# Expert rows gathered ahead of an older tile's scatter on GpSimd's queue

## The chip, the cores and the metric

The kernel runs on one core of a Trainium2 chip. A core has five engines that run side by side and meet at semaphores: TensorE (PE in the profile; PEld is its weight load), VectorE (DVE), ScalarE (ACT), GpSimd (POOL) and SyncE (SP), and 16 DMA engines that serve the transfers all of them issue. The metric is the device time of one execution in microseconds; lower is better.

## The reference

One layer of an encoder over 1024 rows of width 1024, in float32: chunked band attention beside gated linear attention, a gated merge, an output projection, and a mixture of experts. Only the last part is touched. Each row picks a group and two of its experts, and all 32 experts are applied with gates that are zero elsewhere:

```python
g_top, g_idx = lax.top_k(g_prob, 1)
e_top, e_idx = lax.top_k(e_in_group, TOP_K)
e_w = jax.nn.softmax(e_top, axis=-1) * g_top
...
for e in range(N_EXPERTS):
    a = jax.nn.silu(hf @ w_gate[e]) * (hf @ w_up[e])
    y = y + gates[:, e:e + 1] * (a @ w_down[e])
```

There are 1024 rows with 2 experts each, so 2048 pairs of row and expert, and 32 experts. w_gate and w_up are 1024 x 256, w_down is 256 x 1024.

## The kernel before

Stages run one behind another, with a barrier between them: mixer projections, attention, merge and output projection, router, experts, final sum. The router gives each expert a tile of 128 slots: `slot_id[:, t]` names the row that sits in each slot of tile t, `row_id[:, t]` where its result goes, and an empty slot has an index out of bounds, for which nothing is moved. (Overflow tiles, for an expert with more than 128 rows, are branches that this input doesn't take.)

The expert stage (from L1745) goes through 32 tiles, one for each expert. There are three row buffers `hg[t % 3]`, two result buffers `ys[t % 2]` and four weight sets `wgu[t % 4]` (gate and up) and `wdn[t % 4]` (down). What each engine does in step t:

- PE (`step`, L1937): `first_half(t)`, 24 matmuls of 512 columns with the expert's gate and up weights (L1920); `hidden_transposes(t - 1)` (2 at L1806 out of `av`); `gathered_transposes(t + 1)` (8 at L1806 out of `hg`), which waits until the rows of tile t + 1 have landed and, when done, raises `hgT_psum`: that frees the buffer; `second_half(t - 1)`, matmuls with the down weights (L1812).
- ACT (`step`, L1986): a sigmoid (L1991), a rounded copy of the transposed rows (`high_rows(t + 1)`, L1984), a rounded copy of the weights of tile t + 2 (`high_weights`, L1980), which waits for the landing of these weights.
- DVE (`step`, L2048): `take_hidden` (L2032), `low_rows(t + 1)` (L2027), `swiglu` (L2036, L2038), then `low_weights(t + 2)` (L2021) in two halves with `take_output(t - 1)` (L2046) between them. `take_output` copies the result to `ys`, which raises `ys_ready`; it waits until the scatter two tiles back has left that buffer (`ys_stored`).
- SP (L1825): for each expert from the fifth, gate and up weights when `gu_psum` says that the set's user is through with them, and then down weights, on `y_psum`. Both waits stand in one queue, so the gate and up load of the next expert comes right behind the down load.
- POOL (L1847): `gather(t)`, an indirect DMA of tile t's rows of 4 KB out of `h2_dram` (h_rows in the profile) into `hg[t % 3]`, and `scatter(t)`, an indirect DMA out of `ys[t % 2]` to `y_dram` (y_rows), which waits for `ys_ready` of tile t. GpSimd makes the descriptors itself, one instruction after the other, in the order of the code: a wait in front of one holds back all that stand behind it.

Of the kernel before, what the change touches and what calls it, by code (L numbers as in the profile page):

```python
# [50 lines left out]
NG, EPG, NE = 4, 8, 32  # L51
# [18 lines left out]
def layer_kernel(nc, x, g1, wv, wqk, wlr, wd, wout, qg, kg, bog, gup, gbias, relx, g2p, wr, br,  # L70
# [9 lines left out]
    with ExitStack() as top:  # L80
# [9 lines left out]
        def apart(eng):  # L90

            eng.sem_inc(ticks, 1)
# [114 lines left out]
        with ExitStack() as st:  # L207
# [22 lines left out]
            with nc.Block() as block:  # L230
                @block.sync
                def _(sp):
                    for dst, src in ((g1_sb[:], g1), (qg_sb[:, 0:A_PAIRS], qg), (kg_sb[:, 0:A_PAIRS], kg),
                                     (bog_sb[:], bog)):
                        sp.dma_start(dst, src).then_inc(load_small, 16)
                    for t in range(2):
                        sp.dma_start(xin[t][:], x_t[t]).then_inc(x_in[t], 16)
                    for n in range(2):
                        ks = slice(n * KD // 2, (n + 1) * KD // 2)
                        sp.dma_start(wv_raw[0][:, ks, :], wv[:, ks, 0:HALF]).then_inc(wraw_in[n], 16)  # L240
                    for t in range(2, T):

                        sp.wait_ge(hn_ready, t - 1)
                        sp.dma_start(xin[t % 2][:], x_t[t]).then_inc(x_in[t % 2], 16)
                        if t == 3:
                            sp.dma_start(wv_raw[1][:], wv[:, :, HALF:2 * HALF]).then_inc(wraw_in[2], 16)

                    sp.wait_ge(hT_psum, T)
                    sp.dma_start(w0_raw[:], wqk[0]).then_inc(w_in[0], 16)

                    sp.wait_ge(v_psum, T)
                    sp.dma_start(wv_raw[0][:], wv[:, :, 2 * HALF:3 * HALF]).then_inc(wraw_in[3], 16)
                    for g, kept in ((1, vb), (2, rs)):
                        for t in range(T):
                            sp.wait_ge(v_taken, g * T + t + 1)
                            sp.dma_start(y_t[t][:, (g - 1) * HALF:g * HALF], kept[:, t, :]).then_inc(spilled, 16)
# [1488 lines left out]
        with ExitStack() as st:  # L1745
# [44 lines left out]
            def over_tiles(eng, over, tile, o=0):  # L1790

                if o < MAX_OVER:
                    with eng.If(over > o):
                        tile(o)
                        over_tiles(eng, over, tile, o + 1)
# [27 lines left out]
            with nc.Block() as block:  # L1823
# [22 lines left out]
                @block.gpsimd  # L1846
                def _(pool):  # L1847

                    def gather(t):
                        nc.gpsimd.indirect_dma_start(  # L1850
                            hg[t % 3][:], None, h2_dram,
                            bass.IndirectOffsetOnAxis(ap=slot_id[:, t:t + 1].bitcast(U32), axis=0),
                            bounds_check=SEQ - 1, oob_is_err=False).then_inc(hg_in[t % 3], 16)

                    def scatter(t):
                        pool.wait_ge(ys_ready, t + 2)
                        nc.gpsimd.indirect_dma_start(  # L1857
                            y_dram, bass.IndirectOffsetOnAxis(ap=row_id[:, t:t + 1].bitcast(U32), axis=0), ys[t % 2][:],
                            None, bounds_check=2 * SEQ - 1, oob_is_err=False).then_inc(ys_stored[t % 2], 16)

                    def scatter_over(t, u, ready, n, stored):

                        nc.gpsimd.tensor_copy(idy[u][:], row_id[:, bass.ds(t, 1)]).then_inc(ready, 1)
                        pool.wait_ge(ready, n)
                        apart(pool)
                        nc.gpsimd.indirect_dma_start(
                            y_dram, bass.IndirectOffsetOnAxis(ap=idy[u][:, 0:1].bitcast(U32), axis=0), ys[u][:], None,
                            bounds_check=2 * SEQ - 1, oob_is_err=False).then_inc(stored, 16)

                    for t in range(3):  # L1870
                        gather(t)
                    for t in range(NE):
                        if t >= 1:
                            scatter(t - 1)
                        if t + 3 < NE:
                            pool.wait_ge(hgT_psum, t + 1)
                            gather(t + 3)
                    scatter(NE - 1)
                    over = pool.value_load(n_over[0:1, 0:1], min_val=0, max_val=MAX_OVER)

                    for u in range(2):
                        pool.wait_ge(ys_stored[u], NE // 2 * 16)
                    def over_tile(o):
                        pool.wait_ge(o_pe, o * 4 + 4)
                        nc.gpsimd.tensor_copy(idx[0][:], slot_id[:, bass.ds(o + NE, 1)]).then_inc(o_idx, 1)
                        pool.wait_ge(o_idx, o + 1)
                        apart(pool)
                        nc.gpsimd.indirect_dma_start(
                            hg[0][:], None, h2_dram,
                            bass.IndirectOffsetOnAxis(ap=idx[0][:, 0:1].bitcast(U32), axis=0),  # L1890
                            bounds_check=SEQ - 1, oob_is_err=False).then_inc(o_hg_in, 16)
                        pool.wait_ge(o_dve, o * 5 + 5)
                        scatter_over(o + NE, 0, o_idy, o + 1, o_stored)
                        pool.wait_ge(o_stored, o * 16 + 16)
                        pool.sem_inc(o_free, 1)

                    over_tiles(pool, over, over_tile)
# [283 lines left out]
```

## Time and profile before

| | us |
|---|---|
| median of 3 runs | 1413.66 (1411.42 to 1423.13) |
| profiled execution, its own time | 1417.15 |
| its span, first to last instruction | 1415.4 |
| busy in the span: PE, PEld, DVE, ACT, POOL | 1234.8, 911.1, 725.0, 499.8, 109.5 |

The page cuts the span in 40 slices of 35.4 us. The lines below are each engine's busy tenths in these slices, the granted clock of TensorE in tenths of its full speed, the busy share of the 16 DMA engines, and the bytes moved. The expert stage is roughly slices 29 to 39.

```profile
PE   5999999989997898898899998994499999999950
DVE  4501225565544853594322215335667777776725
ACT  4422145355442533633311105231244445444500
POOL 0000000000000000000000000000112232233210
PEclk9999999999999999899899999996599999999985
DMA  5221400100010112113215204221758898899709
GB/s 196 73 97 52 125 0 31 48 17 31 1 35 26 38 53 67 53 38 97 90 41 183 73 36 164 75 73 37 302 223 339 329 351 340 333 358 362 277 34 356
```

### The profile page before, as it was taken

To read this page: it belongs to the slowest core of one execution; us is meant where nothing else is said; L and a number is where in the kernel's file an instruction comes from. 1 tells how busy PE (TensorE), PEld (TensorE's weight loads), DVE (VectorE), ACT (ScalarE), POOL (GpSimd) and SP (SyncE) were. 2 spreads that over 40 slices of the span, in tenths; PEclk is the share of its full clock that TensorE was granted. 3 is DMA by queue.
4 is the path that set the end of the run, shared out by engine and by line. 5 is a ranking of instruction groups with operands and counts; after the bars stand their busy time and mean duration, and the time that the engine had idled before them with its cause. 6 is when DMAs were issued, how large, how long until landed. Compare 5 with 4: busy or idle time off the path is not lost. (4 is left out here: it accounts for less than half of the span.)

```text
span 1415.4 us, 15279 instructions
## 1 busy us (share of the span) xinstructions
PE 1234.8 (87%) x5972; PEld 911.1 (64%) x5972; DVE 725.0 (51%) x1109; ACT 499.8 (35%) x704; POOL 109.5 (8%) x85
## 2 busy tenths in 40 slices
PE   5999999989997898898899998994499999999950
PEld 4888776776774665666566667884366666666630
DVE  4501225565544853594322215335667777776725
ACT  4422145355442533633311105231244445444500
POOL 0000000000000000000000000000112232233210
PEclk9999999999999999899899999996599999999985
DMA  5221400100010112113215204221758898899709
GB/s 196 73 97 52 125 0 31 48 17 31 1 35 26 38 53 67 53 38 97 90 41 183 73 36 164 75 73 37 302 223 339 329 351 340 333 358 362 277 34 356
DMA packets 51916, 192.92 MB, mean 136 GB/s; under 512 B 10225, under 2 KB 14594, under 8 KB 38274
## 3 DMA queue, kind: packets, MB, share of 16 engines
q1 hardware_dynamic: 40322, 166.74, 32.4%
q0 software_dynamic: 9216, 16.80, 3.2%
q10 hardware_dynamic: 2304, 8.39, 1.5%
q8 instruction: 47, 0.77, 0.2%
q14 instruction: 27, 0.22, 0.1%
HBM read 175.11 MB, written 33.55 MB: 147 GB/s over the span
## 5 line engine op out<-in xcount | busy, mean ns | idle before, releaser
L2021 DVE TENSOR_TENSOR wguL<-wgu,wguH 128x2048 fp32r<-128x2048 f32 x64 | 145.8, 2282 | 3.0 <-ACT wguH L1980 3.0
L1980 ACT CAST wguH<-wgu 128x2048 fp32r<-128x2048 f32 x64 | 118.7, 1904 | 20.9 <-PEq L1653 20.9
L171 PE MATMUL ps<-hH,gwH 128*128 128x512 f32 x256 | 112.3, 439 | 10.7 <-ACT gs L201 9.5
L1812 PE MATMUL ps<-wdn,avT 128*128 128x512 f32 x256 | 116.4, 598 | 1.9 <-DVE avT L2032 1.9
L1920 PE MATMUL ps<-wguH,hgH 128*128 128x512 f32 x256 | 113.9, 445 | 4.7 <-DVE hgL L2027 4.7
L171 PE MATMUL ps<-hL,gwH 128*128 128x512 f32 x256 | 103.8, 406 | 0.0
L171 PE MATMUL ps<-hH,gwL 128*128 128x512 f32 x256 | 103.6, 405 | 0.0
L1920 PE MATMUL ps<-wguL,hgH 128*128 128x512 f32 x256 | 101.7, 397 | 0.0
L1920 PE MATMUL ps<-wguH,hgL 128*128 128x512 f32 x256 | 101.5, 397 | 0.0
L1857 POOL DMA_INDIRECT y_rows<-ys,row_id x32 | 68.5, 2141 | 244.3 <-DVE ys L2046 237.5
L1812 PEld LDWEIGHTS ps<-wdn,avT 128*128 128x128 f32 x256 | 46.7, 192 | 48.9 <-issue 46.5
L416 PE MATMUL ps<-wvH,hH 128*128 128x512 f32 x192 | 75.9, 395 | 0.0
L416 PE MATMUL ps<-wvH,hL 128*128 128x512 f32 x192 | 75.2, 392 | 0.0
L416 PE MATMUL ps<-wvL,hH 128*128 128x512 f32 x192 | 75.1, 391 | 0.0
L2027 DVE TENSOR_TENSOR hgL<-ps,hgH 128x1024 fp32r<-128x1024 f32 x32 | 39.2, 1224 | 69.7 <-ACT hgH L1984 69.7
L1268 DVE TENSOR_TENSOR gs<-gs,ps 128x512 f32<-128x512 f32 x16 | 11.0, 687 | 116.6 <-PE ps L182 116.6
L540 PE MATMUL ps<-hH,w_H 128*128 128x512 f32 x160 | 69.9, 437 | 0.0
L171 PEld LDWEIGHTS ps<-hH,gwH 128*128 128x128 f32 x256 | 50.7, 198 | 26.9 <-issue 10.1
L201 ACT ACTIVATE gs<-ps 128x512 f32<-128x512 f32 x32 | 19.1, 597 | 130.4 <-PE ps L171 130.3
L540 PE MATMUL ps<-hH,w_L 128*128 128x512 f32 x160 | 63.7, 398 | 0.0
L540 PE MATMUL ps<-hL,w_H 128*128 128x512 f32 x160 | 63.7, 398 | 0.0
L1920 PEld LDWEIGHTS ps<-wguH,hgH 128*128 128x128 f32 x256 | 49.2, 192 | 22.1 <-issue 7.2
(304 smaller groups left out, 2401.6 us busy)
## 6 DMA issues: line engine op xcount, KB each, us to landing
wgu<-in_w_gate SPq DMA_DIRECT2D x32, 1024.0 KB, 9.1
wgu<-in_w_up SPq DMA_DIRECT2D x32, 1024.0 KB, 12.6
wdn<-in_w_down SPq DMA_DIRECT2D x32, 1024.0 KB, 7.0
xin<-in_x SPq DMA_DIRECT2D x16, 512.0 KB, 3.6
gw<-in_wd SPq DMA_DIRECT2D x16, 512.0 KB, 3.9
w_raw<-in_wqk SPq DMA_DIRECT2D x6, 1024.0 KB, 5.4
wv_raw<-in_wv SPq DMA_DIRECT2D x2, 2048.0 KB, 8.5
gw<-in_wd SPq DMA_DIRECT2D x16, 256.0 KB, 4.5
```

The source lines that it names most:

```text
L171: mm = pe.matmul(ps[:, bank, :], w[n % 2][:, piece], h[:, k, half * HALF:(half + 1) * HALF], start=(k == 0 and m == 0), stop=(k == KD - 1 ...
L201: nc.scalar.activation(gs[j % 2][:], ps[:, bank, :], ACT.Sigmoid).then_inc(gs_ready, 1)
L416: mm = pe.matmul(ps[:, 4 + q % 2, :], h[:, k, tile], w[g % 2][:, k, :], start=(k == 0 and n == 0), stop=(k == KD - 1 and n == 2))
L540: mm = pe.matmul(ps[:, bank, :], w[:, k, cols], h[:, k, toks], start=(k == 0 and i == 0), stop=(k == KD - 1 and i == 2))
L1268: nc.vector.tensor_tensor(gs[u][:], gs[u][:], ps[:, 2 * u + 1, :], ALU.mult).then_inc(m_tmp, 1)
L1812: mm = pe.matmul(ps[:, 5 + n, :], avT[u][:, c, :], wdn[w][:, c, n * HALF:(n + 1) * HALF], start=(c == 0), stop=(c == 1))
L1857: nc.gpsimd.indirect_dma_start(y_dram, bass.IndirectOffsetOnAxis(ap=row_id[:, t:t + 1].bitcast(U32), axis=0), ys[t % 2][:], None, bounds_c ...
L1920: mm = pe.matmul(ps[:, 2 + u, :], x[u][:, k, :], m[:, :, k, :], start=(k == 0 and n == 0), stop=(k == KD - 1 and n == 2))
L1980: nc.scalar.copy(wguH[w % 2][:, :, ks, :], wgu[w][:, :, ks, :]).then_inc(wguH_ready, 1)
L2021: nc.vector.tensor_tensor(wguL[w][:, :, ks, :], wgu[w][:, :, ks, :], wguH[w % 2][:, :, ks, :].bitcast(F32), ALU.subtract).then_inc(wguL_re ...
L2027: nc.vector.tensor_tensor(flat(hgL[u]), two(0), flat(hgH[u]).bitcast(F32), ALU.subtract).then_inc(hgL_ready, 1)
```

## The change

In GpSimd's loop the gather now stands ahead of the scatter, and the scatter is that of tile t - 2 in place of t - 1. The last scatters are written out behind the loop. No wait condition, buffer or other engine is touched.

```diff
                     for t in range(3):
                         gather(t)
                     for t in range(NE):
-                        if t >= 1:
-                            scatter(t - 1)
                         if t + 3 < NE:
                             pool.wait_ge(hgT_psum, t + 1)
                             gather(t + 3)
+                        if t >= 2:
+                            scatter(t - 2)
+                    scatter(NE - 2)
                     scatter(NE - 1)
```

GpSimd's queue at the start of the expert stage, before (L1850 are gathers into hg0, hg1, hg2, printed hg_6768, hg_6769, hg_6770; L1857 are scatters out of ys0 and ys1, printed ys_7788 and ys_7789; the first three rows are tiles 0 to 2):

```order
L1850 DMA hg_6768<-h_rows,slot_id 128x1024
L1850 DMA hg_6769<-h_rows,slot_id 128x1024
L1850 DMA hg_6770<-h_rows,slot_id 128x1024
L1850 DMA hg_6768<-h_rows,slot_id 128x1024 [waits hgT_psum]
L1857 DMA y_rows<-ys_7788,row_id 2048x1024 [waits ys_ready]
L1850 DMA hg_6769<-h_rows,slot_id 128x1024 [waits hgT_psum]
L1857 DMA y_rows<-ys_7789,row_id 2048x1024 [waits ys_ready]
L1850 DMA hg_6770<-h_rows,slot_id 128x1024 [waits hgT_psum]
L1857 DMA y_rows<-ys_7788,row_id 2048x1024 [waits ys_ready]
```

The same place after the change:

```order
L1850 DMA hg_6768<-h_rows,slot_id 128x1024
L1850 DMA hg_6769<-h_rows,slot_id 128x1024
L1850 DMA hg_6770<-h_rows,slot_id 128x1024
L1850 DMA hg_6768<-h_rows,slot_id 128x1024 [waits hgT_psum]
L1850 DMA hg_6769<-h_rows,slot_id 128x1024 [waits hgT_psum]
L1850 DMA hg_6770<-h_rows,slot_id 128x1024 [waits hgT_psum]
L1857 DMA y_rows<-ys_7788,row_id 2048x1024 [waits ys_ready]
L1850 DMA hg_6768<-h_rows,slot_id 128x1024 [waits hgT_psum]
L1857 DMA y_rows<-ys_7789,row_id 2048x1024 [waits ys_ready]
```

The gathers of tiles 4 and 5 have moved ahead of the first scatter. From there on gather and scatter alternate as before, but each gather stands two scatters further ahead: gather 4 stood behind scatter 0 and gather 6 behind scatter 2; now gather 6 stands behind scatter 0.

The end of the same queue, before (the last gather, tile 31, goes to hg1):

```order
L1850 DMA hg_6768<-h_rows,slot_id 128x1024 [waits hgT_psum]
L1857 DMA y_rows<-ys_7789,row_id 2048x1024 [waits ys_ready]
L1850 DMA hg_6769<-h_rows,slot_id 128x1024 [waits hgT_psum]
L1857 DMA y_rows<-ys_7788,row_id 2048x1024 [waits ys_ready]
L1857 DMA y_rows<-ys_7789,row_id 2048x1024 [waits ys_ready]
L1857 DMA y_rows<-ys_7788,row_id 2048x1024 [waits ys_ready]
L1857 DMA y_rows<-ys_7789,row_id 2048x1024 [waits ys_ready]
```

And after:

```order
L1850 DMA hg_6769<-h_rows,slot_id 128x1024 [waits hgT_psum]
L1857 DMA y_rows<-ys_7788,row_id 2048x1024 [waits ys_ready]
L1857 DMA y_rows<-ys_7789,row_id 2048x1024 [waits ys_ready]
L1857 DMA y_rows<-ys_7788,row_id 2048x1024 [waits ys_ready]
L1857 DMA y_rows<-ys_7789,row_id 2048x1024 [waits ys_ready]
L1857 DMA y_rows<-ys_7788,row_id 2048x1024 [waits ys_ready]
L1857 DMA y_rows<-ys_7789,row_id 2048x1024 [waits ys_ready]
```

Six scatters now follow the last gather, where four did; the very last rows are the same. On PE the order of instructions is the same before and after. One step of it, which sets when the two semaphores of POOL's queue rise (the rows of hg raise `hgT_psum`, the last matmul of L1812 leads to `ys_ready`):

```order
L1806 MATMUL ps<-ident,av_7793 128x128 [waits avT_ready,av_ready]
L1806 MATMUL ps<-ident,av_7793 128x128
L1806 MATMUL ps<-ident,hg_6770 128x128 [waits hgL_ready,hg_in2]
L1806 MATMUL ps<-ident,hg_6770 128x128 x7
L1812 MATMUL ps<-wdn_6764,avT_7795 128x512 [waits ys_ready,wdn_in0,avT_ready]
L1812 MATMUL ps<-wdn_6764,avT_7795 128x512 x3
```

## Rows read from the trace of the kernel before

**Rows 1.** Waits of 1041 to 1345 us: who waited for whom, total, times, longest.
```profile
POOL y_rows L1857 <- DVE ys L2046: 211.8, 27, 27.6
...
DVE hgL L2027 <- ACT hgH L1984: 59.6, 29, 4.3
...
PEld ps L1806 <- DMA hg<-h_rows,slot_id: 15.8, 12, 2.3
...
PE ps L1806 <- DMA hg<-h_rows,slot_id: 13.0, 12, 2.1
```

**Rows 2.** Timeline of PE, steps around tile 16: start us, length, what, [idle before].
```profile
1049.51 0.38 PE L1806 MATMUL ps<-ident,av 128*128 128x128 f32 x2
...
1177.34 0.38 PE L1806 MATMUL ps<-ident,av 128*128 128x128 f32 x2
1177.55 1.04 PE L1806 MATMUL ps<-ident,hg 128*128 128x128 f32 x8
...
1187.36 0.38 PE L1806 MATMUL ps<-ident,av 128*128 128x128 f32 x2
1189.18 1.09 PE L1806 MATMUL ps<-ident,hg 128*128 128x128 f32 x8 [1.44 <-DMA hg<-h_rows,slot_id]
...
1199.02 0.38 PE L1806 MATMUL ps<-ident,av 128*128 128x128 f32 x2
```

**Rows 3.** The same timeline, the longest step and the last but one.
```profile
1303.37 0.38 PE L1806 MATMUL ps<-ident,av 128*128 128x128 f32 x2
1305.63 1.78 PE L1806 MATMUL ps<-ident,hg 128*128 128x128 f32 x8 [1.89 <-DMA hg<-h_rows,slot_id]
...
1317.18 0.38 PE L1806 MATMUL ps<-ident,av 128*128 128x128 f32 x2
...
1337.22 0.38 PE L1806 MATMUL ps<-ident,av 128*128 128x128 f32 x2
```

**Rows 4.** Timeline of POOL: gather 3, gather 16, scatter 13, gathers 17 and 19.
```profile
1019.38 0.99 POOL L1850 DMA_INDIRECT hg<-h_rows,slot_id  x1 [2.38 <-PE ps L1806]
...
1178.40 1.01 POOL L1850 DMA_INDIRECT hg<-h_rows,slot_id  x1 [0.31 <-issue]
1185.82 2.27 POOL L1857 DMA_INDIRECT y_rows<-ys,row_id  x1 [6.41 <-DVE ys L2046]
1188.40 1.02 POOL L1850 DMA_INDIRECT hg<-h_rows,slot_id  x1 [0.31 <-issue]
...
1210.09 1.02 POOL L1850 DMA_INDIRECT hg<-h_rows,slot_id  x1 [0.31 <-issue]
```

**Rows 5.** Line L1850, 1041 to 1335 us: issue to landing of the gathers.
```profile
DMA to landing us min/median/max: 6.4/9.4/11.4
```

**Rows 6.** Whole span, lines L1984 and L1850: length in ns (least/median/most), first and last start.
```profile
L1984 ACT CAST hgH<-ps x32: 1012/1012/1012, 1018.6 to 1348.5; 128x1024 fp32r<-128x1024 f32 x32
...
L1850 POOL DMA_INDIRECT hg<-h_rows,slot_id x32: 989/1016/2745, 1010.6 to 1338.3; - x32
```

**Rows 7.** Line L1857, 1041 to 1335 us: issue to landing of the scatters.
```profile
DMA to landing us min/median/max: 7.7/10.0/10.9
```

**Rows 8.** Line L1289, 1041 to 1335 us: issue to landing of the up weights.
```profile
DMA to landing us min/median/max: 9.5/12.7/13.7
```

**Rows 9.** Timelines of SP, ACT and DVE, 1278 to 1300 us.
```profile
1278.90 0.43 SPq L1289 DMA_DIRECT2D wgu<-in_w_up  x1
...
1295.55 3.71 ACT L1980 CAST wguH<-wgu 128x2048 fp32r<-128x2048 f32 x2
...
1279.80 1.22 DVE L2046 COPY ys<-ps 128x1024 f32<-128x1024 f32 x1
...
1299.81 1.22 DVE L2046 COPY ys<-ps 128x1024 f32<-128x1024 f32 x1
...
1281.82 2.27 POOL L1857 DMA_INDIRECT y_rows<-ys,row_id  x1 [6.99 <-DVE ys L2046]
```

**Rows 10.** Windows: length, busy PE, PEld, DVE, ACT, POOL; clock, DMA share, GB/s.
```profile
1190.00:1330.00 140.00, 135.00 (x553) 93.78 (x552) 103.63 (x92) 66.54 (x54) 42.77 (x26) 0.99 0.91 347
...
1277.10:1301.80 24.70, 24.70 (x105) 17.64 (x104) 20.52 (x19) 12.15 (x10) 6.58 (x4) 1.00 0.95 357
...
1320.00:1330.00 10.00, 10.00 (x43) 7.06 (x42) 7.92 (x8) 4.98 (x5) 3.29 (x2) 1.00 0.94 369
```

**Rows 11.** The page's DMA queues (packets, MB, share) and issues (KB each).
```profile
q0 software_dynamic: 9216, 16.80, 3.2%
...
wgu<-in_w_gate SPq DMA_DIRECT2D x32, 1024.0 KB, 9.1
```

## The prediction

> **What bounds the kernel now.** I first read the page's slices. POOL, whose queue is edited, works only in the expert stage, and there PE is busy nine tenths or more, with the DMA engines nearly as busy. So the question is where PE stands still in that stage and for what. The table of waits for 1041 to 1345 us [rows 1] answers: PE waits 12 times, 13.0 us in all, for one thing, the landing of the gathered rows (its weight-load side shows the same 12 stops). The larger entries are waits of engines that have time to spare: POOL's 211.8 us for results to scatter, DVE's 59.6 us for ScalarE's copy of the rows.
>
> The timeline of PE gives what these stops cost. The transposes out of `av` mark each step. From 1177.34 to 1187.36 us a step takes 10.02 us: the rows of tile 15 are there, and their transposes start 0.21 us behind those of `av`. The next step, from 1187.36 to 1199.02 us, takes 11.66: tile 16 lets PE start 1.82 us behind in place of 0.21 [rows 2]. There are 28 such marks from 1049.51 to 1337.22 us, that is 27 steps in 287.71 us [rows 2, 3]. At 10.02 each they would take 270.54, so **17.2 us** are lost. The parts are: the 12 stops with 13.0 us of idle time and, as what is left over, about 2.5 us of slower restart behind them (0.2 each: tile 16 shows 1.44 idle in a step 1.64 too long), and one slow clock. The step from 1303.37 to 1317.18 us is 13.81 long, 3.79 over; its late start explains 2.05 (2.26 less the usual 0.21), and the transposes behind it take 1.78 us where they take 1.04 [rows 2, 3]. The other 1.7 us are TensorE at its lower level, 1.2 GHz in place of 2.4, for a few us; PE had just stood idle for 1.89 us.
>
> Why are the rows late? POOL's timeline: gather 16 is issued at 1178.40 us, behind scatter 12, which waited for DVE [rows 4]. PE wants the rows at 1187.36 + 0.21 = 1187.57, so the gather has 9.2 us. Issue to landing takes 6.4 to 11.4 us, 9.4 in the middle [rows 5]. A coin toss in each step, and a stop gives the next gather that much more time, which is why stops come in nearly every other step.
>
> **The change part by part.** The buffer of gather 19 is that of tile 16, free when PE has transposed it, at 1189.18 + 1.09 = 1190.27 us [rows 2]. Gather 3, the one gather that now waits only for its buffer, tells how fast POOL reacts: it starts at 1019.38, 0.8 us behind ScalarE's first copy at 1018.6, which waits for the same transposes [rows 4, 6]. So gather 19 goes out at about 1191 in place of 1210.09 us [rows 4], 19 us or nearly two steps earlier. It then has 9.2 + 19 = 28 us to land, with 11.4 the worst seen [rows 5]. No gather can be late any more, unless landing grows by 17 us. **Gain: 17.2 us**, if the slow clock goes with the stop in front of it, 15.5 if it does not.
>
> What is queued behind the moved wait? Scatter 16 and, on later, all scatters stand behind gathers that they stood ahead of. Gather t + 3 waits for the transposes of tile t. PE does these before `second_half(t - 2)`, whose result is scatter t - 2, and DVE's copy comes later still. So the new wait is always over before the scatter behind it could go. POOL's own work is 1.0 us for a gather, 2.75 at the longest [rows 6], from about 1191; scatter 13 was issued 1185.82, the next ones a step apart or more, so at 1195.8 at the earliest [rows 4]. 1191 + 2.75 = 1193.8: 2 us to spare. **Cost: nothing**; with that cover gone it would be at most 1.8 us of lateness for a scatter, which has 7 us of its own (below).
>
> The first three gathers and the last scatter keep their places, so the start of the stage and its end don't move. Cost 0; an upper bound is the transfer of two more gathers in the first steps, where nothing else is short.
>
> The transfers themselves: bytes are the same, but each gather now runs without a scatter directly ahead of it in POOL's queue, and in another phase of the weight loads. What could be late next is one of two. A scatter must have landed before DVE's copy two tiles on: copies at 1279.80 and 1299.81, scatter of the first issued 1281.82, so 18.0 us, and it takes 10.9 at worst [rows 7, 9]. The up weights of an expert: issued 1278.90, wanted by ACT at 1295.55 (through steps without a stop), so 16.6 us; they take 12.7, 13.7 at worst [rows 8, 9]. Cushion: 7.1 and 3 to 4 us. Neither is touched as long as the DMA engines keep up.
>
> Do they? A step moves 3 x 1.049 MB of weights and, over 32 tiles, 16.80 / 32 = 0.525 MB of rows [rows 11], 3.67 MB. At 10.02 us that is 366 GB/s. The three undisturbed steps from 1277.10 to 1301.80 moved 357 at a busy share of 0.95, one window 369 at 0.94 [rows 10]. By the first row the full engines would do 357 / 0.95 = 376. So at 366 they are about 0.97 busy: it fits, barely. This unknown I bound from 347 (the mean of 1190 to 1330 us, stops included) to 376, and take the upper end, as the busy share says that even 357 left a rest.
>
> The rule that speaks against this change stands in the Trainium skill, page "HBM Reference", section "Specifications (TRN2)": a core effectively has about 358 GB/s of its memory (while one that streams alone measures well above). By that, an estimate, a step would take 3.67 / 0.358 = 10.25 us. The trace's window of 369 lies above it.
>
> **Sum.** Profiled execution: 1417.15 - 17.2 = 1400.0 us. It lies 3.5 over the median of the runs, 1413.66. If these 3.5 us are elsewhere, the median goes to 1396.5. If they are more stops than the other runs have, the others have less to gain, 13.7, and come to the same 1400. I take the middle, **1398 us**, own range 1394 to 1402.
>
> **The rivals.**
> *DMA becomes the bound.* With the stops gone PE asks for 366 GB/s all the time; the stops were also pauses in which the transfers caught up. If only 357 are to be had, the rate of the undisturbed stretch [rows 10], a step's bytes take 10.28 us, 0.26 behind in each of 27 steps, 7.0 in all. The cushion takes the first 4, the last 3 come back as waits of ACT for weights: gain 14.2, time 1398 + 3 = 1401, chance 0.10. If only 347 are to be had: 10.58 a step, 15.1 behind, 11 come back, gain 6, time 1409, chance 0.12. For both: busy shares of 0.9 and over. Against: a share of 0.95 is not 1, and one window had 369. The Trainium skill's 358 GB/s ("HBM Reference", "Specifications (TRN2)") would be the milder of the two.
> *The stops are mostly the profiled run's.* A landing against 9.2 us with a median of 9.4 turns on tenths: if it were 0.5 us quicker in the plain runs, about half the stops would be gone already. Gain 6 to 10, time 1404 to 1408. For it: runs spread by 12 us, which tells that something tosses coins, and the profiled one isn't the lowest. Against: 3.5 us is all that lies between it and the median. Chance 0.14.
> *Slower: the scatters become late.* The mechanism is a gather packed ahead of each scatter in POOL's DMA queue, so that the scatter's landing passes 18.0 us; then DVE's copy to `ys` waits, and with it the second half of the weights' low part, then PE. It decides from 7.1 us more than the worst landing [rows 7]. To be slower than now each of some 28 steps must lose over 0.61 us: to be 1% slower (14.1 us) it takes 1.1 us a step, 1428 us. Gathers and scatters share that queue already, one of each in a step, so I see no such growth. Chance 0.03.
> *The change does nothing.* It would take gathers that land at a time set by something other than their issue. The issue-to-landing times of 6.4 to 11.4 us at issues that differ by microseconds speak against it. Time 1414, chance 0.03.
>
> **How the numbers follow.** Forecast 0.58, DMA 0.10 and 0.12, plain runs with fewer stops 0.14, slower 0.03, nothing 0.03. The range has to leave out no more than 2 in 10: from 1392 (forecast with a few more stops in the plain runs than in the profiled one) to 1408. A measurement of this kernel can tell about 1% from no change, here 14.1 us, so "faster" begins at 1399.5. Of the forecast's 0.58 about four fifths lie below it (0.47), of the milder DMA case half (0.05): 0.52 faster. Slower by over 1%: 0.03. The rest, 0.45, is within 1%.
>
> **What would show it.** In the profile after: PE's wait for hg gone from the table between 1041 and 1345 us; marks 10.02 us apart throughout; a gather on POOL about 1 us behind the hg transposes and some 4 to 5 us ahead of a scatter; scatter landings still near 10 us and up weights' under 16.6; no window of the stage below full clock behind the first steps. Wrong it would be if ACT waits for weights (L1980), DVE for `ys_stored` at L2046, or steps are longer than 10.02 us with no PE idle time.

## The result and the profile after

The changed kernel takes 1407.65 us in the median (1404.77 to 1410.96, 14 runs) where the kernel before takes 1414.95 (1411.42 to 1423.13, 14 runs): a ratio of 0.9944, 95% interval 0.9929 to 0.9959. It is faster by 7.3 us, a little under half of the 15.7 us that were forecast (1413.66 to 1398), and within the 1% that the prediction called no change. The profiled execution took 1406.51 us, 10.6 less than that of before.

The first thing to look at is the table of waits of the same stretch, 1041 to 1345 us, that answers to [rows 1]:

```profile
ACT wguH L1981 <- DMA wgu<-in_w_up: 29.6, 19, 2.5
DVE wguL L2022 <- ACT wguH L1981: 27.5, 19, 2.4
POOL hg L1850 <- PE ps L1806: 23.8, 12, 9.7
...
PEld ps L1812 <- DVE avT L2033: 7.9, 14, 1.0
DVE avT L2033 <- PE ps L1806: 6.6, 12, 0.8
POOL y_rows L1857 <- issue: 5.8, 1, 5.8
...
PE ps L1812 <- DVE avT L2033: 4.3, 11, 0.8
```

PE's 12 stops for gathered rows are gone, all of them. A wait that was nowhere before stands in their place: ScalarE waits 19 times for the up weights, 29.6 us in all, VectorE waits as often for ScalarE, and that reaches PE in front of the down matmuls: its weight loads stand still 14 times, 7.9 us in all, its matmuls 11 times. The other engines' line numbers are one higher than before.

Landing times answer to [rows 5, 7, 8]: in order the gathers, the scatters, the up weights, all of 1041 to 1335 us (issue to landing, least/median/most).

```profile
DMA to landing us min/median/max: 4.2/11.0/11.9
...
DMA to landing us min/median/max: 6.5/10.1/11.6
...
DMA to landing us min/median/max: 12.1/18.3/19.6
```

Gathers take 11.0 us now, more than the 9.2 us of room that they had before, but now they have 28. Scatters are as they were. The up weights went from 12.7 to 18.3 us, past the 16.6 us of room that they have before ScalarE wants them. They didn't jump: the same line from 1041 to 1168 us, and from 1168 to 1335:

```profile
DMA to landing us min/median/max: 12.1/15.7/18.9
...
DMA to landing us min/median/max: 17.4/19.0/19.6
```

PE's timeline shows both halves. A good step, early, then a late one (start, length, what, [idle before]):

```profile
1048.01 0.38 PE L1806 MATMUL ps<-ident,av 128*128 128x128 f32 x2
...
1138.19 0.38 PE L1806 MATMUL ps<-ident,av 128*128 128x128 f32 x2
1138.41 1.04 PE L1806 MATMUL ps<-ident,hg 128*128 128x128 f32 x8
...
1148.21 0.38 PE L1806 MATMUL ps<-ident,av 128*128 128x128 f32 x2
...
1210.63 0.38 PE L1806 MATMUL ps<-ident,av 128*128 128x128 f32 x2
1210.85 1.04 PE L1806 MATMUL ps<-ident,hg 128*128 128x128 f32 x8
1212.33 3.70 PE L1812 MATMUL ps<-wdn,avT 128*128 128x512 f32 x8 [0.44 <-DVE avT L2033]
...
1221.34 0.38 PE L1806 MATMUL ps<-ident,av 128*128 128x128 f32 x2
...
1346.89 0.38 PE L1806 MATMUL ps<-ident,av 128*128 128x128 f32 x2
```

From the mark at 1037.99 us on, 12 steps of 10.02 follow each other, the undisturbed pace. From 1158.23 to 1346.89 us the 18 steps take 188.7 us, 10.5 each, 8.3 over. The chain inside a late step, from the timeline of ACT, DVE, SP (same columns):

```profile
1213.13 1.01 POOL L1850 DMA_INDIRECT hg<-h_rows,slot_id  x1 [0.31 <-issue]
...
1214.75 3.72 ACT L1981 CAST wguH<-wgu 128x2048 fp32r<-128x2048 f32 x2 [1.82 <-DMA wgu<-in_w_up]
1216.06 0.33 SPq L1292 DMA_DIRECT2D wdn<-in_w_down  x1
...
1216.68 2.29 DVE L2022 TENSOR_TENSOR wguL<-wgu,wguH 128x2048 fp32r<-128x2048 f32 x1 [1.71 <-ACT wguH L1981]
1218.89 1.22 DVE L2047 COPY ys<-ps 128x1024 f32<-128x1024 f32 x1
1220.03 2.28 DVE L2022 TENSOR_TENSOR wguL<-wgu,wguH 128x2048 fp32r<-128x2048 f32 x1
```

ScalarE casts 1.82 us late, so VectorE is late with the low part, with the copy to ys and with avT of the next step; PE waits for the last. That moves the posting of the next weights too: a late load makes the next one start late.

The next two windows answer to [rows 10] (length, busy PE, PEld, DVE, ACT, POOL, clock, DMA share, GB/s):

```profile
1048.00:1168.30 120.30, 120.30 (x505) 84.86 (x504) 94.28 (x84) 60.48 (x48) 37.82 (x25) 1.00 0.92 354
1168.30:1336.90 168.60, 164.06 (x674) 113.56 (x673) 128.18 (x113) 81.83 (x64) 52.34 (x31) 1.00 0.88 335
```

In the first stretch PE asks for all it can use, and the engines deliver 354 GB/s at a busy share of 0.92, while the up weights land later and later. (The second window ends in steps that have no weights left to load.)

### The profile page after: what moved, and what is told of

Same layout as the page of the kernel before. It is cut to its first block and busy times, and to the rows that moved or that the text cites. A ratio compares the mean times of both kernels' runs of the same rounds, so it can differ in the third digit from the quotient of the medians.

```text
span 1404.8 us, 15279 instructions
## 1 busy us (share of the span) xinstructions
PE 1233.6 (88%) x5972; PEld 910.6 (65%) x5972; DVE 725.3 (52%) x1109; ACT 502.2 (36%) x704; POOL 109.6 (8%) x85
## 5 line engine op out<-in xcount | busy, mean ns | idle before, releaser
L2022 DVE TENSOR_TENSOR wguL<-wgu,wguH 128x2048 fp32r<-128x2048 f32 x64 | 146.0, 2286 | 30.5 <-ACT wguH L1981 30.5
L1981 ACT CAST wguH<-wgu 128x2048 fp32r<-128x2048 f32 x64 | 118.8, 1905 | 50.6 <-DMA wgu<-in_w_up 29.6
L1812 PE MATMUL ps<-wdn,avT 128*128 128x512 f32 x256 | 117.0, 600 | 6.5 <-DVE avT L2033 6.2
L171 PE MATMUL ps<-hH,gwH 128*128 128x512 f32 x256 | 112.0, 437 | 10.7 <-ACT gs L201 9.5
L1857 POOL DMA_INDIRECT y_rows<-ys,row_id x32 | 68.5, 2142 | 204.5 <-DVE ys L2047 198.7
L1812 PEld LDWEIGHTS ps<-wdn,avT 128*128 128x128 f32 x256 | 46.1, 190 | 56.4 <-issue 45.9
L171 PEld LDWEIGHTS ps<-hH,gwH 128*128 128x128 f32 x256 | 50.6, 198 | 26.8 <-issue 10.1
## 6 DMA issues: line engine op xcount, KB each, us to landing
wdn<-in_w_down SPq DMA_DIRECT2D x32, 1024.0 KB, 12.3
```

The lines of the kernel that those rows point to most:

```text
L171: mm = pe.matmul(ps[:, bank, :], w[n % 2][:, piece], h[:, k, half * HALF:(half + 1) * HALF], start=(k == 0 and m == 0), stop=(k == KD - 1 ...
L1812: mm = pe.matmul(ps[:, 5 + n, :], avT[u][:, c, :], wdn[w][:, c, n * HALF:(n + 1) * HALF], start=(c == 0), stop=(c == 1))
L1857: nc.gpsimd.indirect_dma_start(y_dram, bass.IndirectOffsetOnAxis(ap=row_id[:, t:t + 1].bitcast(U32), axis=0), ys[t % 2][:], None, bounds_c ...
L1981: nc.scalar.copy(wguH[w % 2][:, :, ks, :], wgu[w][:, :, ks, :]).then_inc(wguH_ready, 1)
L2022: nc.vector.tensor_tensor(wguL[w][:, :, ks, :], wgu[w][:, :, ks, :], wguH[w % 2][:, :, ks, :].bitcast(F32), ALU.subtract).then_inc(wguL_re ...
```

## The experiments

Three theories on why the weights are late. A: the rate, the 16 DMA engines together cannot bring 3.67 MB in 10.02 us. B: lopsided, the rows occupy the first 44 to 81 of a tile's 128 slots (computed from the reference's routing of this input), and so perhaps only some of the 16 DMA engines carry them. C: the place of the row transfers against the posting of the weights.

### Rows spread over the slots

```diff
+nc.gpsimd.iota(iot_s[:], pattern=[[1, 16], [16, 8]], base=0, channel_multiplier=0).then_inc(r_iota, 1)
...
-link(v.tensor_tensor(R[:, c, :, :], io[:].unsqueeze(1).broadcast_to([P, T, P]),
+link(v.tensor_tensor(R[:, c, :, :], io_s[:].unsqueeze(1).broadcast_to([P, T, P]),
```

> The changed kernel, with the rows of a tile spread over the 128 slots in place of the first 44 to 81 of them (rank r goes to slot (r mod 16) x 8 + r / 16), so that each group of 8 partitions holds 2 to 6 rows. Theory A (supply: the DMA engines together cannot bring 3.67 MB in 10.02 us): nothing changes, steps of 10.5 us in the second half, about 1408. Theory B (lopsided: a row's engine goes by its partition, so half of the engines carry all rows and the weights land with the slowest engine; the Trainium skill, page DMA: Bandwidth & Descriptors, section Specifications, gives 8 partitions per engine): all steps 10.02, ACT no longer waits for weights, about 8 us off, 1399 to 1400. Theory C (place: the gather's packets fall into the weights' burst): as A, about 1408.

1405.93 us (1402.64 to 1408.86, 8 runs), ratio to before 0.9917 [0.9894, 0.9941]; the changed kernel's own 0.9944 [0.9929, 0.9959] overlaps. ACT waits 17.9 us, 13 times. Its steps stay at 10.02 until about 1238 us and then take 10.4 to 10.7. So the same end is reached 8 steps later in this execution, which is the quickest of its 8.

This doesn't put B out, because the edit doesn't do what it was built for. The trace keeps each packet that the DMA engines moved. In this version the first gather, from 1013.4 to 1014.7 us, has 144 packets, nine for each engine (eight slots and the count on the semaphore), and 50 of them are rows. Put in order by their times, packet behind packet, eight series have six or seven rows each, and eight have none. A series of six reads row, row, row, empty, row, row, row, empty. So the eight slots of an engine are two runs of four neighbours and not one run of eight. The edit puts the ranks 0 to 63 on the first four slots of each group of eight, and with them the rows are on half of the engines again. No version of this study shares them over all 16.

### Gate and up weights posted first

```diff
                         load_gate_up(sp, wgu[u], e, wgu_in[u])
-                        sp.wait_ge(y_psum, e - WR + 1)
-                        load_down(sp, wdn[u], e, wdn_in[u])
+                        if e > WR:
+                            sp.wait_ge(y_psum, e - WR)
+                            load_down(sp, wdn[(e - 1) % WR], e - 1, wdn_in[(e - 1) % WR])
```

> The changed kernel, with SyncE issuing the gate and up load of expert e ahead of the down load of expert e - 1, on the end of first_half in place of that of second_half, about 6 us earlier. Bytes and rate are untouched; the cushion of the up weights grows from 4 to 10 us. Theories A and B both: the rate stays 350 to 364 GB/s and the load falls behind as before, by 7 to 8 us over the stage, but the cushion now holds it: ACT's waits for weights go (29.6 us, 19 times, now at most a few), steps 10.02, 1399 to 1401. If the transfers fall behind by more than that (347 GB/s or less), a part comes back, 1403 to 1406. Theory C says the same of this run; it speaks only of why the weights are late.

1399.85 us, ratio 0.988 [0.983, 0.993]. Gate and up weights are posted 4.9 us earlier (5.1 us behind PE's mark of a step in the changed kernel, 0.2 here; 1143.28 to 1138.19, 1139.09 to 1138.90). No wait of ACT for weights is left, and every step from 1038.70 to 1339.30 us is 10.02. So the late weights were all that stood between the changed kernel and the forecast's 1400. But the first half of the expectation fails: the rate did not stay under 364. The windows of this kernel:

```profile
1100.00:1200.00 100.00, 100.00 (x421) 70.52 (x419) 79.38 (x70) 50.01 (x40) 32.90 (x20) 1.00 0.95 363
1200.00:1300.00 100.00, 100.00 (x421) 70.51 (x420) 79.31 (x70) 50.02 (x40) 32.90 (x20) 1.00 0.96 371
```

371 GB/s over 100 us where the gauge has 360 for the other posting, and the up weights land in 11.3 to 12.0 us from 1200 to 1300 us, not later than in the 100 us before. Nothing falls behind. Again in more rounds:

> The changed kernel with gate and up posted 4.5 us earlier, again, in more rounds and beside the kernel before: the ratio was 0.988 [0.983, 0.993] from few runs. All steps of 10.02 give 1417.15 - 17.2 = 1400 of the profiled execution; expected 0.986 to 0.992.

1399.48 us (1397.70 to 1401.43, 6 runs) against 1418.16 (17 runs), ratio 0.9869 [0.9841, 0.9898]; all steps 10.02 again. It is the best version of this study.

### A gauge of the transfers

A third of `first_half` is left out (expectation below), so that PE is no longer the pace.

```diff
-for n, (x, m) in enumerate(((hgH, wguH[u]), (hgL, wguH[u]), (hgH, wguL[w]))):
+for n, (x, m) in enumerate(((hgH, wguH[u]), (hgH, wguL[w]))):
```

> A gauge. The changed kernel with a third of first_half left out (the products of the rows' low part, 8 of 24 matmuls; the result lacks that correction), which takes PE's own step from 10.02 to about 8.2 us. So the steps go by the transfers from the start. Theory A: 10.2 to 10.5 us a step, 350 to 360 GB/s, span as after within 3 us. If the rate could be 376 as the prediction took: 9.8 us a step, span 7 to 10 us shorter than after's 1404.8. Theory C (place and not rate): below 9.5.

Where loads set the pace, from the scatter at 1098.95 to that at 1305.26 us, 20 steps take 206.3 us, 10.3 each, and the window of that part says 360 GB/s at a share of 0.93:

```profile
1060.00:1310.00 250.00, 216.28 (x828) 139.61 (x827) 191.29 (x173) 123.53 (x98) 79.98 (x49) 0.96 0.93 360
```

That is theory A's figure, in steps 3% longer than PE's 10.02; the 9.8 us of the prediction's 376 GB/s and C's under 9.5 are wrong. It is the figure of this order of posting and no ceiling, as the early posting had 371. (The span, 1391.3 us, is 13.5 shorter than after's, not within 3 as expected: the first steps, fed by what was loaded ahead, and the last ones, without loads, follow the lighter PE.) With the rows spread as well:

> The gauge of the run before it with the rows spread over the slots. Theory A: the same step as there, within 0.1 us. Theory B: the slow half of the engines loses half of its rows, 0.262 MB against 0.229 MB per engine and step: the step shrinks by about an eighth, from about 10.3 to 9.0 us, some 30 us in all over the stage, and the rate goes over 390 GB/s.

The same 20 steps, 1100.55 to 1307.49 us, take 10.3 us each again; span 1394.6 us. Neither 9.0 us nor 390 GB/s. As the edit leaves the rows on half of the engines, this too is no test of B, and the traces speak for B. First a window of the gauge without the spread, just before SyncE posts the next loads (1210.00 us), then one of the changed kernel around such a posting (1205.33 us):

```profile
1207.50:1210.50 3.00, 3.00 (x8) 1.44 (x7) 1.91 (x1) 2.87 (x2) 0.00 (x0) 0.89 0.52 182
...
1205.00:1206.00 1.00, 1.00 (x5) 0.72 (x4) 0.00 (x0) 1.00 (x1) 0.00 (x0) 1.00 0.58 225
```

The share of 0.52 is half of the engines at work and half without any. By the packets of 1207.6 to 1211.0 us, 9 engines are busy in the median and move 72 rows of transfers posted before; the others went through their empty slots just before (packets of 4 bytes) and have run dry. In the changed kernel it is 10 engines and 23 rows from 1204.6 to 1206.4 us. An estimate of the load: a weight packet of 8 KB takes 0.309 us in the median and a row packet 0.159 (changed kernel, 1100 to 1200 us). In a step each engine has 24 of the first, and each of the eight with rows 16 of the second, as a tile has 64 rows on average, in and out. That is 9.96 us of the 10.02 for these eight, and 7.42 for the others. Eight engines have no room, while the mean of all 16 looks as if there were some.

### Three loads together, but earlier

```diff
                         sp.wait_ge(gu_psum, e - WR + 1)
+                        if e > WR + 1:
+                            sp.wait_ge(y_psum, e - WR - 1)
+                            load_down(sp, wdn[(e - 2) % WR], e - 2, wdn_in[(e - 2) % WR])
                         load_gate_up(sp, wgu[u], e, wgu_in[u])
-                        sp.wait_ge(y_psum, e - WR + 1)
-                        load_down(sp, wdn[u], e, wdn_in[u])
```

> The changed kernel with the three loads of a step still posted together, but 4.5 us earlier, at the end of first_half (down weights of expert e - 2, then gate and up of expert e). Same bytes, same burst of 3 MB. What it tells apart: in the changed kernel the engines' busy share falls to 0.52 to 0.64 for 2 us in each step, just as SyncE posts, while the up weights of the step before have not landed. Theory A1 (posted too late: the quick engines run dry because the next posting hangs on PE): the dips go, steps 10.02, 1399 to 1402, like the early posting of gate and up alone. Theory A2 (a burst of three loads is what makes the rate fall): steps stay over 10.02 or the up weights' landing grows without end, 1404 to 1409.

1400.87 us, ratio 0.9884 [0.9846, 0.9922]; every step 10.02. The burst is not to blame (A2 is out). But A1's reason is not right either: the dip of the busy share is still there, as the 1 us windows around a posting at 1205.25 us show, and the steps do not suffer from it.

```profile
1204.00:1205.00 1.00, 1.00 (x6) 0.81 (x5) 0.92 (x1) 0.00 (x0) 1.00 (x1) 1.00 0.94 381
1205.00:1206.00 1.00, 1.00 (x10) 0.94 (x9) 0.42 (x1) 0.39 (x1) 0.80 (x1) 1.00 0.58 225
```

The up weights' landing, of 1100 to 1200 us and of 1200 to 1300 us in this kernel:

```profile
DMA to landing us min/median/max: 15.0/15.2/16.3
...
DMA to landing us min/median/max: 15.1/15.3/17.4
```

It settles at 15.2 us (17.4 at the very end), at the same bytes and the same pace of PE at which it grew from 12 to 19 in the changed kernel. What differs is where the row transfers stand. In the changed kernel a scatter goes out 3.8 us behind the posting (1132.89, 1136.70 us) and the gather at 7.3; here the gather goes out 1.9 us behind it (1135.11, 1136.97) and the scatter at 8.3.

### Without the down weights

```diff
-                        load_down(sp, wdn[u], e, wdn_in[u])
+                        sp.sem_inc(wdn_in[u], 16)
```

> The changed kernel without the loads of the down weights from the fifth expert on (the first four experts' weights are used again, so the result is wrong from there). 2.62 MB a step in place of 3.67. Theory A: the transfers keep up with ease, up weights land in under 11 us, no wait of ACT for them, steps 10.02, about 1397 to 1399. If the waits came from the gather's or the scatter's place and not from the load on the engines, some would stay.

1399.78 us in one run, all steps 10.02, the engines at 252 to 266 GB/s, gathers land in 5.3 us, the up weights in 9.8. Less load removes the late weights without any other posting. The same edit in the kernel before:

> The kernel before without the loads of the down weights from the fifth expert on (results wrong from there). If the gathers of the kernel before are late only because the weights' packets stand in their way, they land in about 5.3 us as in the changed kernel without these loads, under the 9.2 they have: no stop of PE, steps of 10.02, about 1400, the same time as that kernel's 1399.8. If their lateness came from standing behind the scatter in GpSimd's queue, they would still land after 8 us or more and some stops would remain.

1401.37 us in one run. Gathers land in 4.4 to 5.0 us, no stop is left: the order that the change gives up is as good as the new one when the engines have room. A scatter in front does not make a gather late by itself; it takes the weights' packets.

### The kernel before with early weights

The edit of the second experiment, in the kernel before.

> The kernel before (gather behind the scatter) with gate and up posted 4.5 us earlier. If the gather's late issue is a limit of its own, the stops of PE for gathered rows stay: the gather still has 9.2 us and takes about 10, 10 to 20 stops, 1408 to 1418. If the weights' posting were the whole cause, it would reach the 1400 of the changed kernel with early posting.

1432.55 us, ratio 1.0132 [1.0084, 1.0179]: slower, by more than expected. The same edit that gives about 8 us on top of the change costs 17 us without it. PE's waits, and POOL and SP around one gather:

```profile
PE ps L1806 <- DMA hg<-h_rows,slot_id: 23.6, 14, 3.0
```

```profile
1202.57 0.33 SPq L1288 DMA_DIRECT2D wgu<-in_w_gate  x1
1202.94 0.43 SPq L1289 DMA_DIRECT2D wgu<-in_w_up  x1
...
1203.43 1.02 POOL L1853 DMA_INDIRECT hg<-h_rows,slot_id  x1 [0.31 <-issue]
```

The gather now starts 0.5 us behind 2 MB of fresh weights, where it had started 5.5 us behind them (1182.90 for the up load, 1188.40 us for gather 17). It takes 11.2 us in the middle (8.6 to 12.3), against 9.2 that it has. Stops are longer (3.0 us at most), and the window from 1200 to 1300 us has a mean granted clock of 0.95. The four steps that are over 14 us long have 0.88 each, where the steps between stand at 1.00: behind the stop TensorE runs for a while at the lower of its two levels, as in [rows 3].

### One scatter in place of two

```diff
-                        if t >= 2:
-                            scatter(t - 2)
-                    scatter(NE - 2)
+                        if t >= 1:
+                            scatter(t - 1)
```

> The gather in front of the scatter, but of tile t - 1 (one scatter moved past in place of two). Then gather t + 3 waits for scatter t - 2, so it goes out about 10 us earlier than before and has 19 us to land, 12 at worst. Theory A (weights late, the gather's place doesn't matter once it is in time): like the changed kernel, 1406 to 1409. Theory C (its place in the weights' burst costs): another time than the changed kernel by more than 2 us, since the gather now is issued right behind a scatter, as in the kernel before.

1407.94 us (9 runs), ratio 0.9941 [0.9919, 0.9964], ACT waits 27.7 us, 17 times: the changed kernel over again. Once the gather is in time, a further place ahead is worth nothing. On C this says little: against the posting at 1134.82 us the scatter stands at 3.8 us as in the changed kernel, and the gather at 6.3 in place of 7.3.

### The spread in the kernel before

> The kernel before with a tile's rows spread over all groups of 8 partitions. Spreading made the changed kernel's up weights 1.6 us earlier in the middle, and its time 1405.9 against 1417.3 of before on the same chip. If the spread quickens the gather itself (rows on all 16 engines in place of about half of them), it lands under 9.2 us more often: stops from 12 to fewer than 6, 1405 to 1411. If it doesn't: 12 stops or more, 1412 to 1420.

1415.92 us, ratio 0.9989 [0.9967, 1.0012]. Gathers 9.6 us, PE stops 11 times: no effect. The rows stay on half of the engines here too, so that was to be expected.

### Each scatter one place later

```diff
-                        if t >= 2:
-                            scatter(t - 2)
+                        if t >= 3:
+                            scatter(t - 3)
+                    scatter(NE - 3)
                     scatter(NE - 2)
```

> The changed kernel with each scatter held back by one more place: gather t + 3 stands in front of the scatter of tile t - 3, so the scatter goes out right behind the gather, about 8.5 us behind the posting of the weights in place of 3.8. The weights are posted as in the changed kernel, with the same cushion of 16.6 us. Posting 4.5 us earlier made the up weights' landing settle at 15.2 us and the rate rise to 369 GB/s, where it grew to 19 at 350 to 360; that also moved the scatter to about 8 us behind the posting. Theory C (the scatter's place against the burst sets how far the weights fall behind): landing settles under 16.6, steps of 10.02, about 1400. Theory D (only the cushion helps: the weights fall behind by some us whatever the rows do): landing grows to 18 or 19 and ACT waits, 1406 to 1410. If the scatter itself becomes late (it has about 15 us to land, takes 10 to 12), DVE waits at L2046's copy and the time rises over 1410.

1401.49 us (1396.87 to 1402.47, 4 runs), ratio 0.9866 [0.9826, 0.9905]. ACT's waits are a third of the changed kernel's, and the first comes late:

```profile
ACT wguH L1982 <- DMA wgu<-in_w_up: 9.8, 10, 1.3
```

The landing of the up weights, of 1100 to 1200 us, then of 1200 to 1300 us:

```profile
DMA to landing us min/median/max: 12.4/15.5/16.8
...
DMA to landing us min/median/max: 16.6/17.7/18.2
```

It still grows, but later and less: 20 steps of 10.02 before the first longer one, and 368 GB/s from 1200 to 1300 us where the changed kernel had 354. Weights, cushion and bytes are as in the changed kernel, so moving the scatter does change how soon the weights land (C, in part). D alone would have given 1406 and more. One thing moves along with the scatter and isn't told apart from its place: its descriptors take GpSimd 1.01 us in place of 2.28 (last section).

## Why the prediction was right and where it failed

**What bounded the kernel.** Right. The 12 stops for gathered rows were real, and all went. The start of the gather moved as worked out: from 19 us earlier the gather had 28 us, and landed in 11.9 at worst.

**The cost of the new wait in POOL's queue.** Nothing, as forecast: scatters land in 10.1 us, and no engine waits for them. The gather goes out 0.8 us behind the transposes in a good step, as worked out, and 6.7 us ahead of a scatter (1140.24 and 1146.95 us), not 4 to 5.

**The gain of 17.2 us.** Realized in full for the first 12 steps; 8.3 us of it were given back afterwards. From 1049.51 to 1347.24 us the kernel before took 297.7 us for 28 steps (27 up to [rows 3]'s last mark and one more of 10.02), the changed one 288.9 (1048.01 to 1336.87): 8.9 us gained, where 28 steps of 10.02 would be 280.6 and the gain 17.2. Of the 10.6 us between the two profiled executions, the rest is a loop that began 1.5 us earlier and small differences that the change doesn't reach.

**The step that failed** is the supply: "By the first row the full engines would do 357 / 0.95 = 376. So at 366 they are about 0.97 busy: it fits, barely." The share is a mean over 16 engines, and dividing by it takes the load as even. It was 0.92 while the weights fell behind, at 354 GB/s; the gauge gives 360 for this posting. The term "376" measures 354 to 360, some 2 to 3% under PE's demand in place of 3% over it, and the packets show why a share under 1 left no rest: eight engines carry the rows and are full by the estimate above, the other eight run dry in each step. The forecast took the upper end of its own bounds for that share. Its base was thin as well: the window of 24.7 us holds two steps of 10.02 (1283.33 to 1303.37) and a piece of the one before, not three.

The first rival had the mechanism: the stops as pauses in which transfers caught up, ScalarE waiting for weights, the cushion of 16.6 us used up first (the first wait of 0.3 us for a load issued 1123.72 that took 17.0, the next of 0.86 for 17.6), and 1401 to 1409 us with a chance of 0.22. It deserved the larger share. Its milder case, 357 GB/s and 10.28 us a step, is near what the gauge shows; its price of 3 us was too small, since it let the lag grow by 0.26 us a step, where the landing grew from 12.1 us to 17.6 over nine steps (loads at 1043.6 and 1133.7 us), 0.6 a step. A load has landed only with its sixteenth count, so it goes by the slowest of them. The late steps took 10.48 us in the mean, between the rival's 10.28 and 10.58, and 8.3 us came back, between its 3 and 11. That the measured 1407.65 still lies inside the stated range of 1392 to 1408 is owed to this rival; the forecast itself, 1398 us, is 9.7 off.

**The cushion** (16.6 us from the up load's issue to ScalarE's cast) is confirmed within the changed kernel: a landing of 17.0 us gives a wait of 0.3 and one of 17.6 a wait of 0.86, so it is 16.7. (The two versions with early posting have 4.5 to 5 us more, so their landings say nothing on it.)

**The other rivals.** Late scatters did not occur. That the stops were mostly the profiled run's is refuted by the versions without any wait: 1399.5 to 1401 us in plain runs, 14.7 to 18.7 us under the kernel before measured beside them, so about 17 us were there to be had. "Nothing happens" is out by the interval.

**The rate of 358 GB/s.** The Trainium skill, page "HBM Reference", section "Specifications (TRN2)", has about 358 GB/s per core, and says that a core streaming alone measures well above. As a ceiling the first is refuted here by 371 GB/s over 100 us; the second statement agrees with it. The changed kernel's 354 and the gauge's 360 lie near the first figure by the order of the transfers, as the same bytes a step went at 371 in another.

**Still open** is how much of the lateness the uneven load makes, as no version relieves it, and why the place of the row transfers changes what the engines deliver under the same uneven load. The trace's landing events show the halves too. A load counts its semaphore up 16 times. Worked out from these events, mean over the down loads of the stage, us between the first count and the eighth, and between the first and the last:

```
                              8th    16th
before                        0.5    2.3
after                         0.5    6.5
after, rows spread            0.5    5.7
after, gate and up first      0.9    4.4
after, three loads early      0.6    4.8
after, each scatter later     0.6    4.8
```

Eight counts come together in every version; the others trail, and trail furthest where the up weights are late. The counts don't carry an engine's name; that the trailing eight are those with the rows is likely from the packets and not shown. A second hint: a row packet took 0.170 us in the mean in the changed kernel and 0.160 in the two versions with early posting (1100 to 1200 us).

## What to carry to other kernels

When a stall is removed and the DMA engines are 0.9 busy, treat the stall as the pause in which they catch up, and price what comes next at the rate of the busiest undisturbed stretch, not at that rate divided by its busy share. That share is a mean: ask which of the engines carry the load, here the rows of half-empty tiles, and check in the trace that an edit meant to spread it does so. A transfer's place is worth something only up to the point where it is in time; behind that, look at the loads whose wait stands behind another's in one queue: here SyncE could post the gate and up weights almost 5 us earlier for nothing. And test such edits together: posting the weights early gained about 8 us with the gathers ahead and lost 17 us without.

## What the runs showed of the hardware

A mean busy share of the DMA engines of 0.92 need not leave room: loads were overdue at 0.92 to 0.93, while other versions ran at 0.96.

An indirect transfer of 128 slots of which 50 hold rows used eight engines for the rows (six or seven each) and eight for empty slots alone, with two runs of four neighbouring slots on each engine (version with the spread, 1013.4 to 1014.7 us).

A scatter's descriptors took GpSimd 2.28 us in the changed kernel, and 1.01 in the version with later scatters. The line of the scatter in the one and in the other, 1041 to 1335 us:

```profile
L1857 POOL DMA_INDIRECT y_rows<-ys,row_id x28: 1884/2277/2283, 1046.5 to 1326.1; - x28
```

```profile
L1857 POOL DMA_INDIRECT y_rows<-ys,row_id x29: 1004/1011/2275, 1054.9 to 1331.9; - x29
```

The first run beside VectorE's subtraction of the weights (L2022, two inputs from SBUF; 1209.65 to 1211.93 us, the scatter 1210.55 to 1212.83), the second beside shorter work that reads PSUM. The Trainium skill, page "GPSIMD Engine Reference", section "1. Specifications", names contention with VectorE instructions of two SBUF inputs; the trace agrees. VectorE's own 2.28 us for that subtraction did not change. Whether the shorter descriptor making has a part in the 1401.49 us of the later scatters no run tells.
